# Attention scores of a hybrid decoder as three single-pass products of high and low parts

**Profiler page.** One profiled execution on the slowest core, in us unless ns is written; L12 is line 12 of the kernel. 1 busy time (PEld: TensorE's weight loads), 2 busy tenths in 40 slices (PEclk: granted clock), 3 DMA queues, 4 the chain that ended last, 5 costly groups with the idle time before them and its releaser, 6 DMA issues.

```text
span 2385.1 us, 32695 instructions
## 1 busy us (share of the span) xinstructions
PE 2271.2 (95%) x12724; PEld 1854.7 (78%) x12724; DVE 1202.6 (50%) x2284; ACT 996.0 (42%) x2125; POOL 1128.9 (47%) x824
## 2 busy tenths in 40 slices
PE   6989997999999999999988999979999999999997
PEld 5677876788878888888766777867887888888886
DVE  4768778544442344440157778775445333444302
ACT  5545544455442333332265455445455224333222
POOL 4365366243345555554443564453443555555542
PEclk9999998999999999999989999989999999999998
DMA  4212111122233333333321111102222333333332
GB/s 138 62 45 58 54 47 39 52 74 75 72 87 97 97 93 97 97 97 98 97 63 58 45 54 54 56 26 67 76 76 67 96 97 93 96 97 96 97 97 84
DMA packets 98506, 183.34 MB, mean 77 GB/s; under 512 B 10928, under 2 KB 11056, under 8 KB 98224
## 3 DMA queue, kind: packets, MB, share of 16 engines
q1 hardware_dynamic: 98352, 181.26, 26.8%
HBM read 179.12 MB, written 2.10 MB: 76 GB/s over the span
## 4 chain that ended last, share of the span: by engine, by line
PE 83%; DVE 12%; ACT 4%; issue 1%; DMA 0%; POOL 0%; SPq 0%; DVEq 0%; ACTq 0%
PE bank L1311 80%; DVE left L1013 1%; PE bank L1377 1%; DVE conv_acc L861 1%; ACT w_hi L532 1%; DVE z_act L861 1%; DVE left L861 1%; PE bank L1606 1%; DVE ob_lo L858 1%; DVE packed_rows L858 1%; DVE decay L1047 1%; ACT v_b L543 1%; DVE best L1008 0%; DVE inv L1077 0%; DVE packed L1080 0%
## 5 line engine op out<-in xcount | busy, mean ns | idle before, releaser
L447 POOL TENSOR_TENSOR w_lo<-w_raw,w_hi 128x512 fp32r<-128x512 f32 x668 | 930.6, 1414 | 1159.2 <-ACT w_hi L532 1159.2
L1311 PE MATMUL bank<-xn_hi,w_hi 128*128 128x512 f32 x1936 | 785.5, 406 | 11.1 <-POOL w_lo L447 3.6
L1311 PE MATMUL bank<-xn_lo,w_hi 128*128 128x512 f32 x1936 | 781.5, 404 | 0.4 <-POOL xn_lo L509 0.4
L1311 PE MATMUL bank<-xn_hi,w_lo 128*128 128x512 f32 x1936 | 781.7, 404 | 0.0
L532 ACT ACTIVATE w_hi<-w_raw 128x512 fp32r<-128x512 f32 x668 | 384.8, 624 | 738.6 <-PE bank L1311 734.6
L1311 PEld LDWEIGHTS bank<-xn_hi,w_hi 128*128 128x128 f32 x1936 | 369.4, 191 | 93.4 <-issue 12.0
L1311 PEld LDWEIGHTS bank<-xn_lo,w_hi 128*128 128x128 f32 x1936 | 369.0, 191 | 78.7 <-issue 4.0
L1311 PEld LDWEIGHTS bank<-xn_hi,w_lo 128*128 128x128 f32 x1936 | 369.8, 191 | 75.8 <-issue 5.4
L858 DVE TENSOR_TENSOR residual<-residual,bank 128x512 f32<-128x512 f32 x32 | 22.0, 686 | 258.6 <-PE bank L1311 258.4
L1311 PE MATMUL bank<-mid_hi,w_hi 128*128 128x512 f32 x352 | 137.0, 389 | 0.0
L1311 PE MATMUL bank<-mid_hi,w_lo 128*128 128x512 f32 x352 | 137.0, 389 | 0.0
(11 more groups left out here) (251 smaller groups left out, 3344.2 us busy)
## 6 DMA issues: line engine op xcount, KB each, us to landing
w_raw<-w_tiles SPq DMA_DIRECT2D x668, 256.0 KB, 2.6
residual<-x_t SPq DMA_DIRECT2D x4, 512.0 KB, 5.2
out_t<-normalised SPq DMA_DIRECT2D x8, 256.0 KB, 2.1
rope<-rope SPq DMA_DIRECT2D x1, 1024.0 KB, 10.3
mats<-mats SPq DMA_DIRECT2D x1, 704.0 KB, 7.7
vecs_all<-vecs SPq DMA_DIRECT2D x1, 133.0 KB, 7.6
```

The lines of the kernel that those rows point to most:

```text
L447: nc.gpsimd.tensor_tensor(w_lo[j][:], w_raw[j][:], w_hi[j][:].bitcast(F32), ALU.subtract).then_inc(s_lo, 1)
L1311: return nc.tensor.matmul(out, lhsT, rhs, start=start, stop=stop)
```

**Starting point.**

| | before |
|---|---|
| median of 3 runs (lowest to highest) | 2393.89 us (2388.29 to 2395.19) |
| the profiled execution, own time | 2386.92 us |
| its span | 2385.1 us |
| mean granted TensorE clock | 0.978 |
| TensorE busy | 2271.2 us, 95% |
| VectorE busy | 1202.6 us, 50% |
| ScalarE busy | 996.0 us, 42% |
| GpSimd busy | 1128.9 us, 47% |
| chain that ended last | PE 83%, DVE 12%, ACT 4%, issue 1% |

**Task.**

```python
q_b = apply_rope(q_b.reshape(B, L, DSA_HEADS, DSA_HEAD_DIM), cos_a, sin_a)   # 8 heads of 128
k_b = apply_rope(k_b.reshape(B, L, DSA_HEADS, DSA_HEAD_DIM), cos_a, sin_a)
...
s = jnp.einsum('bqhd,bqkhd->bqhk', qb.astype(jnp.float32), ks) * (dh ** -0.5)
s = jnp.where(valid[:, :, None, :], s, -jnp.inf)
p = jax.nn.softmax(s, axis=-1)
return jnp.einsum('bqhk,bqkhd->bqhd', p, vs).astype(q.dtype)
```

**Change tried.** Behind the rotary, ScalarE copies `rq` and `rk` into `fp32r` tiles (`q_hi`, `k_hi`) and VectorE subtracts these from `rq` and `rk` (`q_lo`, `k_lo`). The blocks of 256, 384 and 512 keys are each three `fp32r` products that add up in one bank: hi x hi, hi x lo, lo x hi. The block of 128 keys stays as it was. For heads 1 to 7 ScalarE makes the copies after it has put away the output of the head before, for head 0 after the v projection inside the last `gdn`; VectorE subtracts behind the rotary of k and ahead of the gate. TensorE waits for `k_lo` ahead of the block of 256 keys.

```diff
--- before.py
+++ after.py
@@ -219,6 +219,9 @@
         front0 = slot(8)
         dx0, dxs, dx1, dxt, rq, rk = (sb(n, [SEQ], at=front0 + j * ROW)
                                       for j, n in enumerate(("dx0", "dxs", "dx1", "dxt", "rq", "rk")))
+        split_at = {True: (16, 17, 20, 21), False: (40, 41, 42, 43)}
+        rotated = {first: [sb(f"{n}{int(first)}", [SEQ], F32R, at=slot(k)) for n, k in zip(("rq_hi", "rq_lo", "rk_hi", "rk_lo"), split_at[first])]
+                   for first in (True, False)}
         dv = sb("dv", [SEQ], at=slot(52))
         d_tanh = sb("d_tanh", [SEQ], at=slot(53))
         sg0 = slot(14)
@@ -353,8 +356,8 @@
         top_v = steps("topk_dve", [m for r in range(ROUNDS) for m in
                                    [f"max{r}_{t}" for t in TOPK_TILES] + [f"held{r}"] + [f"take{r}_{t}" for t in TOPK_TILES]])
         bias_v = steps("bias_dve", [f"bias{t}" for t in TOPK_TILES])
-        dsa_fa = steps("dsafront_act", ["xq", "xsq", "xk", "xsk", "xv", "ga"])
-        dsa_fv = steps("dsafront_dve", ["cq", "snq", "q", "ck", "snk", "k", "ga"])
+        dsa_fa = steps("dsafront_act", ["xq", "xsq", "xk", "xsk", "xv", "qhi", "khi", "ga"])
+        dsa_fv = steps("dsafront_dve", ["cq", "snq", "q", "ck", "snk", "k", "qlo", "klo", "ga"])
         dsa_p = steps("dsa_pe", ["vt"] + [f"S{t}" for t in qt4] + [m for t in qt4 for m in (f"T{t}", f"O{t}")])
         dsa_v = steps("dsa_dve", ["go0", "m0", "n0", "go1", "m1", "n1", "go2", "m2", "n2", "i0", "p0", "go3", "m3", "n3", "i1", "p1", "i2", "p2", "i3", "p3"])
         dsa_a = steps("dsa_act", ["vt"] + [f"e{t}" for t in qt4] + [f"T{t}" for t in qt4] + ["o"])
@@ -720,6 +723,16 @@
                 if between:
                     between()
                 w_hi_after(l, tile)
+                if hd == 0 and m == 2:
+                    dsa_split(l, hd)
+
+            def dsa_split(l, hd):
+
+                t = l * NH + hd
+                q_hi, _, k_hi, _ = rotated[hd == 0]
+                for n, dst, src in (("q", q_hi, rq), ("k", k_hi, rk)):
+                    act.wait_ge(dsa_fv.sem, dsa_fv.after(t, n))
+                    copy(dst[:], src[:]).then_inc(dsa_fa.step(f"{n}hi"), 1)
 
             def dsa(l, hd, ahead):
                 t = l * NH + hd
@@ -746,6 +759,7 @@
                 act.wait_ge(dsa_p.sem, dsa_p.after(t, f"O{NC - 1}"))
                 copy(o_b[:, hd, :], bank[7][:]).then_inc(dsa_a.step("o"), 1)
                 if ahead:
+                    dsa_split(l, hd + 1)
                     dsa_front(l, hd + 1, 3)
 
             def merge_gate(l, i, jm):
@@ -1168,7 +1182,12 @@
                     if hd > 0:
                         dve.wait_ge(dsa_p.sem, dsa_p.after(t - 1, f"S{NC - 1}"))
                     rotary(dsa_fv, t, out[:], x0, xs, cos_a, sin_a, (f"c{n}", f"sn{n}", n))
-                elif m == 3:
+                elif m == 2:
+                    q_hi, q_lo, k_hi, k_lo = rotated[hd == 0]
+                    for n, x, hi, lo in (("q", rq, q_hi, q_lo), ("k", rk, k_hi, k_lo)):
+                        dve.wait_ge(dsa_fa.sem, dsa_fa.after(t, f"{n}hi"))
+                        tt_(lo[:], x[:], hi[:].bitcast(F32), ALU.subtract).then_inc(dsa_fv.step(f"{n}lo"), 1)
+                else:
                     dve.wait_ge(dsa_fa.sem, dsa_fa.after(t, "ga"))
                     V.tensor_scalar(sg_a[:, hd, :], d_tanh[:], 0.5, 0.5, ALU.mult, ALU.add).then_inc(dsa_fv.step("ga"), 1)
 
@@ -1203,6 +1222,7 @@
                 if ahead:
                     dsa_front(l, hd + 1, 0)
                     dsa_front(l, hd + 1, 1)
+                    dsa_front(l, hd + 1, 2)
                     dsa_front(l, hd + 1, 3)
 
             def merge(l, i):
@@ -1596,9 +1616,18 @@
                 pe.wait_ge(dsa_a.sem, dsa_a.done(t))
                 columns(bank[2], chunks(dv)).then_inc(dsa_p.step("vt"), 1)
                 pe.wait_ge(dsa_fv.sem, dsa_fv.after(t, "k"))
+                q_hi, q_lo, k_hi, k_lo = rotated[hd == 0]
                 for q in qt4:
                     n = (q + 1) * P
-                    mm(bank[3 + q][:, :n], rq[:, q * P:(q + 1) * P], rk[:, :n]).then_inc(dsa_p.step(f"S{q}"), 1)
+                    tokens = slice(q * P, n)
+                    if q == 0:
+                        mm(bank[3][:, :n], rq[:, tokens], rk[:, :n]).then_inc(dsa_p.step("S0"), 1)
+                    else:
+                        if q == 1:
+                            pe.wait_ge(dsa_fv.sem, dsa_fv.after(t, "klo"))
+                        mm(bank[3 + q][:, :n], q_hi[:, tokens], k_hi[:, :n], True, False)
+                        mm(bank[3 + q][:, :n], q_hi[:, tokens], k_lo[:, :n], False, False)
+                        mm(bank[3 + q][:, :n], q_lo[:, tokens], k_hi[:, :n], False, True).then_inc(dsa_p.step(f"S{q}"), 1)
                     fill(8 if q < NC - 1 else 17, 0 if q < NC - 1 else KD)
                 for q in qt4:
                     pe.wait_ge(dsa_v.sem, dsa_v.after(t, f"p{q}"))
```

**After the run.** About level: a run takes 0.31% more time than it did.

The kernel became slower by 0.3%: ratio to the kernel before 1.0031, 95% interval 1.0021 to 1.0041. The median of 19 runs is 2395.7 us, against 2388.84 us of 19 runs of the kernel before taken along with them. Both profiled executions lie near the median of their kernel: 2386.92 us before and 2394.22 us after.

What follows compares the result with a forecast made beforehand. The prediction took TensorE to bound the kernel in the sparse-attention heads. Its terms, -6 us saved in the heads, +9 in the scans and +2 in head 7, summed to +5 us: 2399 us, range 2388 to 2407.

Steps and rivals of the forecast that it cites:

- within 0.3%: Whole kernel: outcome that the time stays within 0.3% of the kernel before; chance 0.54.
- slower by over 0.3%: Whole kernel: outcome that the time rises by more than 0.3% over the kernel before; chance 0.38.
- Sparse-attention heads save what TensorE saves: Score products of the 16 heads: TensorE's saving counts in full, about 0.39 us a head, 6 us together.
- Heads 1 to 6 hide the two copies and two subtractions: Heads 1 to 6: copies (0.60 us each) and subtractions (0.69 us each) fit into idle time of ScalarE and VectorE.
- In the scan VectorE must wait for the copies and subtract, which moves the update of `v_b` by 4.5 us: Head 0's split, last recurrent scan: VectorE's search starts near 438.5, moving the `v_b` update from 435.37 to about 440.
- What that delay costs, 4.5 us a layer: Last recurrent scan: the later `v_b` update holds up the next products, adding 4.5 us a layer, 9 in all.
- Head 7, 1 us a layer of added cost: Head 7: no dense fill parts the score blocks and low keys come only at 644.8; 1 us a layer, 2 in all.
- The way to the other side, that the scan has slack to take up the split: Last scan: VectorE's wait ends in slack, costing some 1 us a layer, time about 2390 us; no chance of its own given.

**Why the prediction was right in its direction and where its terms were off.**

Forecast were 2399 us, 5 us above the 2393.89 us of before, in a range from 2388 to 2407, with "within 0.3%" likeliest and "slower by over 0.3%" next. Measured: 2395.7 us, slower by a ratio of 1.0031 (1.0021 to 1.0041), 7 us above the 2388.84 us of the kernel before in 19 runs. The ratio lies just above 0.3% and its interval on both sides of it, so it does not tell the two outcomes apart. The forecast time lies 3 us above the measured one although the slowdown was forecast 2 us too small, because its base of three runs was 5 us above that later median. The main cause: for head 0 the change puts VectorE's wait for ScalarE's copies and two subtractions into the last recurrent scan of each layer, ahead of the update of `v_b` on which TensorE waits. The scan is timed here from its second product of `v_b` to the v transposes of head 0. The scan grew from 15.1 to 21.8 us in both layers, 2 x 6.7 = 13.4 us, more than the 2 x 2.65 = 5.3 us that all 16 heads gained. With the split of head 0 alone left out, or with it moved whole behind the scan, the scan was back at 15.1 us and the ratio at 0.998.

Point by point:

- **Sparse-attention heads save what TensorE saves: right.** Forecast 0.39 us a head, measured 0.43: four heads took 112.10 us before and 110.38 after. The 512-wide block went from 0.86 to 0.68 us. The Trainium skill ("FP8 and Floating Point Precision", section "TensorE Precision Notes") says that true float32 takes four passes through the array. The trace agrees in size: 0.86 us is 3.8 times the 0.227 us of one single-pass product.
- **Heads 1 to 6 hide the two copies and two subtractions: right.** In the trace after, TensorE waits for the low keys only twice, 0.7 us each, both in head 7, once a layer.
- **In the scan VectorE must wait for the copies and subtract, which moves the update of `v_b` by 4.5 us: right.** The update moved from 435.37 to 440.97 us, of which 1.16 us is an earlier offset between the two runs: 4.4 us. Of it the wait for the copy is 2.0 us and the two subtractions are 2.4 us.
- **What that delay costs, 4.5 us a layer: the term that was mis-sized.** It measured 6.7 us. The forecast let TensorE go on at full speed behind the wait, and so put the slow stretch at nothing without a reason. Instead TensorE was granted 0.52 of its clock from 441 to 447 us (1.2 GHz for most of it), and the chunk of the scan behind the wait took 6.51 us, 2.55 more than its 3.96. The sign stood in the trace before: a wait of 4.04 us at 402 to 406 us with a granted clock of 0.51 from 405.8 to 421.8 us behind it. With the wait cut from 4.10 to 2.20 us, by leaving VectorE only the wait for the copies in the scan, the low clock came too, and cost 1.6 us. The Trainium skill ("TensorE: Matmul & The Clock Gate", section "What's actually happening") says that the gate passes 2.4 GHz or 1.2 GHz by how busy TensorE has recently been. The trace agrees: the granted clock was 1.00 in the same stretch of the kernel before and fell when TensorE had stood still since 437.2 us (0.86 from 437 to 441 us, then 0.52). It did not fall after every such wait: one of 3.15 us at 386 to 389 us in the trace before had 1.00 behind it.
- **Head 7, 1 us a layer of added cost: close.** From its v transposes to the first merge product it took 13.50 us before (643.29 to 656.79) and 13.90 after (648.12 to 662.02): 0.4 us more, where a head otherwise has 0.43 less, so 0.8 us.
- **The way to the other side, that the scan has slack to take up the split: it did not happen.** From one product of `v_b` to the next the chunk went from 3.96 to 8.22 us, nearly the whole 4.4 us of the delay.

Sum by the traces: 2 x (6.72 - 2.65) = +8.1 us. The timed kernels say +7 us and the two spans +7.3. The 2.65 is the stretch from head 0's v transposes to the first merge product, 209.74 us before and 207.09 after. Against the traces the 5 us of the forecast lack 2 x 2.55 = 5.1 us of low clock and have some 1 us a layer too much elsewhere: 0.65 in the heads, and the rest in the wait and the end of the scan. These errors partly cancel, which is luck: the 5 us came closer to the 7 measured than the working behind them.

Settled is that head 0's split in the scan is the loss, and that VectorE's share of it does the damage: with the copies left in the scan and only the subtractions and their waits moved out, the scan took 15.13 us. With VectorE's wait for the copies left there and only the subtractions moved out it took 19.0 us, so the wait alone carries 3.9 of the 6.7 us. Not settled is what brings the low clock behind one wait and not behind another. Nor is it settled whether the better placed kernels beat the kernel before: their intervals (0.9963 to 1.0000, 0.9964 to 1.0000 and 0.9961 to 1.0005) reach or touch 1, though the stretch of the heads is 2.1 to 2.6 us a layer shorter in their traces.

**What to carry to other kernels.**

Price added work at each place where it is issued: the same two copies and two subtractions were free in six heads of a layer, cost 0.8 us in the last one, and cost 6.7 us in the first, because there they stood in front of an update that the busiest engine was waiting for. Look in particular at the first and the last pass of a pipelined loop, whose preparation runs in another stage. A stall of TensorE can cost more than its length: look in the trace before for slow stretches behind waits as long as the one that you expect, and give them a place in the range, as here one wait of 4.10 us brought 2.55 us on top.

**What the runs showed of the hardware.**

- The low clock came behind a wait of TensorE of only 2.20 us, in both layers: the chunk behind took 1.6 us more after 2.20 us of wait, and 2.55 us more after 4.10 us. Length is not all: in the first layer the same wait of 3.15 us ahead of the scan was followed by a clock of 1.00 in the kernel before, and by 0.50 (394 to 396 us) in the kernel without head 0's split. Waits of 0.53 us in the scan and of 1.3 us at its end were followed by full speed in every kernel.
- A single-pass product of 256 columns starts 0.117 us after the one before, although its weight load is recorded with 0.188 us (median): the load did not hold these products that far apart.
- VectorE's subtraction of two 128x512 tensors took 0.68 us while GpSimd stood idle and 1.75 us while GpSimd converted weights (it was busy from 436.15 to 439.11 us in the trace after, and the slow one ran from 437.91). The one just before it, also in that stretch, took 0.84 us.
